# A mixture-of-experts encoder block: another order of GpSimd's work on each tile, and earlier loads and splits

## The edit

In the expert loop, GpSimd's work of a turn is put in another order, and a gather of rows no longer holds the engine until it has landed. In the routing block, the first tile's rows are gathered already, some splits of weights are moved forward, and VectorE's steps are reordered. The mixer's first strips are loaded inside the meta block, into space that no longer overlaps the meta strips; the transposes of the next rows come in pairs. ScalarE runs a Silu of one unused column at the end of a turn.

```diff
@@ expert loop, GpSimd
                 def gather_rows(g):
 ...
                       .then_inc(rows_in, 16)
-                    hold(po, rows_in, g * 16 + 16)
 ...
-                gather_rows(0)
+                hold(po, rows_in, 16)
                 gather_base(-1)
 ...
                 gather_rows(1)
                 with po.Fori(0, total) as g:
-                    hold(po, t_ready, g * 2 + 4)
-                    gather_rows(g + 2)
-                    store_rows(g - 2)
                     store_part(g - 1)
                     deviation(g - 1)
                     hold(po, part_out, g * 16 + 16)
                     gather_base(g)
+                    hold(po, t_ready, g * 2 + 4)
+                    gather_rows(g + 2)
+                    store_rows(g - 2)
@@ expert loop, ScalarE
                         measure(g - 1)
+                        a.activation(unused[:, :], minus_half[:, :], ACT.Silu)
@@ expert loop, VectorE
+                for c in range(weights["done_early"], GC):
+                    split_lo(0, c)
+                evacuate(0)
+                for c in range(GC, 2 * GC):
+                    split_lo(0, c)
                 v.memset(aT_hi[:, :, :].bitcast(FP32), 0.0)
 ...
-                for c in range(2 * GC):
-                    split_lo(0, c)
-                evacuate(0)
 ...
                         with v.If(g == swap):
-                            for c in range(GC):
+                            for c in range(GC - 1):
                                 split_lo(e + 1, c)
 ...
                         evacuate(g * 2 + 2)
+                        with v.If(g == swap):
+                            split_lo(e + 1, GC - 1)
                         normalise(g - 2)
@@ routing block, GpSimd
                 po.wait_ge(got_in, 16)
+                x_at = weights["x_at"]
+                po.wait_ge(first_rows, 1)
+                po.tensor_copy(x_at[:, :], row_index[:, 2:3, 0]).then_inc(weights["x_at_set"], 1)
+                hold(po, weights["x_at_set"], 1)
+                po.indirect_dma_start(out=weights["rows"][:, :], out_offset=None, in_=h1[0:h1.shape[0] // 2, :],
+                                      in_offset=bass.IndirectOffsetOnAxis(ap=x_at[:, 0:1], axis=0))\
+                  .then_inc(weights["rows_in"], 16)
@@ routing block, ScalarE: half of the early high splits ahead of the lists
+                split_hi(range(weights["early"] // 2))
 ...
+                split_hi(range(weights["early"] // 2, weights["early"]))
@@ routing block, VectorE: weigh() and place_rows() earlier, bounds later, and
+                for c in range(weights["done_early"]):
+                    v.wait_ge(weights["hi_ready"], c + 1)
+                    v.tensor_tensor(weights["w_lo"][:, c, :], weights["raw"][:, c, :],
+                                    weights["w_hi"][:, c, :].bitcast(FP32), ALU.subtract)\
+                     .then_inc(weights["lo_ready"], 1)
@@ mixer
-        meta_raw = place([weights + 4 * 4 * D], "meta_raw", [P, META_RAW, D])
+        meta_raw = place([weights], "meta_raw", [P, META_RAW, D])
 ...
+                for s in range(RAW):
+                    for dst, src in strip_dmas(*strips[s], raw[:, s, :]):
+                        sp.dma_start(dst, src).then_inc(raw_in[s], 16)
 ...
-        HX_AT = {WO0 - 1 + i: i for i in range(2 * TILES)}
+        HX_AT = {WO0 + 2 * i: (2 * i, 2 * i + 1) for i in range(TILES)}
```

More of the change, by code:

```diff
@@ L357, in mixer @@
         tp = banks[6:8]
+        raw_in = [sem(f"raw_in{i}") for i in range(RAW)]
         with ExitStack() as c1, nc.Block() as block:
@@ L364, in mixer @@
             gains_in = sem1("gains_in")
-            raw_in = [sem1(f"meta_raw_in{i}") for i in range(META_RAW)]
+            meta_raw_in = [sem1(f"meta_raw_in{i}") for i in range(META_RAW)]
             ln_step, ln_moments, ln_rstd, ln_gained, ln_done = (
@@ L390, in load_strip @@
                     for dst, src in strip_dmas(*meta_strips[n], meta_raw[:, n % META_RAW, :]):
-                        sp.dma_start(dst, src).then_inc(raw_in[n % META_RAW], 16)
+                        sp.dma_start(dst, src).then_inc(meta_raw_in[n % META_RAW], 16)
                 sp.dma_start(hm, t["meta"]).then_inc(meta_in, 16)
@@ L557, in _ @@
                     uses[n % META_RAW] += 16 * len(strip_dmas(kind, i, meta_raw[:, 0, :]))
-                    pe.wait_ge(raw_in[n % META_RAW], uses[n % META_RAW])
+                    pe.wait_ge(meta_raw_in[n % META_RAW], uses[n % META_RAW])
                     if n == 0:
@@ L566, in _ @@
                     mm.then_inc(pj_ready, 1)
-        raw_in = [sem(f"raw_in{i}") for i in range(RAW)]
         x_in = [sem(f"x_in{i}") for i in range(TILES)]
@@ L681, in block_of_loads @@
                             sp.dma_start(xs[:, i1, :], x[bass.ds(nxt * TOK + i1 * P, P), :]).then_inc(x_in[i1], 16)
-                for s in range(ahead):
-                    load_raw(s)
                 block_of_loads(0, True)
@@ L826, in block_of_strips @@
                             take_rows(b, RT_AT[s])
-                        if s in HX_AT:
-                            q = HX_AT[s]
+                        for q in HX_AT.get(s, ()):
                             a.wait_ge(hx_ready, b * 2 * TILES + q + 1)
@@ L1314, in load_expert_chunk, with route @@
     sp.dma_start(dst, expert_chunk(t, e, c)).then_inc(weights["raw_in"][c], 16)
-def route(nc, t, tb, records, keep, weights):
+def route(nc, t, tb, records, h1, keep, weights):
     G, E = t["w_rg"].shape[1], t["w_re"].shape[1]
@@ L1338, in route @@
         upto, first, spare = sb("r_upto", [P, E]), sb("r_first", [P, E]), sb("r_spare", [P, E])
+        start = sb("r_start", [P, E])
         tile_row_f, tile_row = sb("r_tile_row_f", [P, 1]), sb("r_tile_row", [P, 1], I32)
@@ L1351, in route @@
         tile_rows_ready, got_in, turned_up = sem("r_tile_rows_ready"), sem("r_got_in"), sem("r_turned_up")
-        hi_made, lo_made, worth_made, listed_up = (
-            sem("r_hi_made"), sem("r_lo_made"), sem("r_worth_made"), sem("r_listed_up"))
+        hi_made, lo_made, worth_made, listed_up, first_rows = (
+            sem("r_hi_made"), sem("r_lo_made"), sem("r_worth_made"), sem("r_listed_up"), sem("r_first_rows"))
         with nc.Block() as block:
@@ L1377, in _, with split_hi @@
                 po.wait_ge(got_in, 16)
+                x_at = weights["x_at"]
[5 more added lines that the diff above has]
+                  .then_inc(weights["rows_in"], 16)
             @block.scalar
             def _(a):
+                def split_hi(chunks):
+                    for c in chunks:
+                        a.wait_ge(weights["raw_in"][c], 16)
+                        a.activation(weights["w_hi"][:, c, :], weights["raw"][:, c, :], ACT.Copy)\
+                         .then_inc(weights["hi_ready"], 1)
                 a.wait_ge(diff_ready, 1)
                 exponentials(a, r).then_inc(exp_ready, 1)
+                split_hi(range(weights["early"] // 2))
                 for j in range(2 * TILES):
@@ L1409, in _ @@
                 v.memset(row_index[:, 0:2, 2:4], int(NOWHERE))
+                v.wait_ge(exp_ready, 1)
+                weigh(v, link, r, tb)
                 v.wait_ge(counted, 1)
@@ L1423, in _ @@
                 v.tensor_tensor(tile_row[:, :], tile_row_f[:, :], tile_no[:, :], ALU.add).then_inc(tile_rows_ready, 1)
+                link(v.tensor_scalar(start[:, :], first[:, :], float(P), None, ALU.mult))
+                link(v.tensor_tensor(r["earlier"][:, :, :], r["earlier"][:, :, :],
+                                     ranks[:, 0:TILES * E].rearrange("p (t e) -> p t e", e=E), ALU.add))
+                link(place_rows(v, link, r, tb, start))
+                v.tensor_scalar(in_tile_i[:, :], tb["slot"][:, :], P - 1, None, ALU.bitwise_and)
+                link(v.tensor_scalar(tile_of_i[:, :], tb["slot"][:, :], P.bit_length() - 1, None, ALU.arith_shift_right))
+                v.tensor_copy(in_tile[:, :], in_tile_i[:, :])
+                link(v.tensor_copy(tile_of[:, :], tile_of_i[:, :]))
+                for j in range(2 * TILES):
+                    v.tensor_scalar(hot_hi[:, j, :], count_up[:, 0:MT], tile_of[:, j:j + 1], None, ALU.is_equal)\
+                     .then_inc(hi_made, 1)
+                    v.tensor_scalar(hot_lo[:, j, :], count_up[:, :], in_tile[:, j:j + 1], None, ALU.is_equal)\
+                     .then_inc(lo_made, 1)
                 v.tensor_copy(bounds[:, 0, :], first[:, :])
@@ L1449, in _ @@
                 link(v.tensor_scalar(second[:, :], code[:, :], float(SECOND), float(SECOND), ALU.is_ge, ALU.mult))
-                v.tensor_tensor(row_index[:, 2:, 0], code[:, :], second[:, :], ALU.subtract)
+                v.tensor_tensor(row_index[:, 2:, 0], code[:, :], second[:, :], ALU.subtract).then_inc(first_rows, 1)
                 v.tensor_tensor(slot_weight[:, 2:], turned[:, P:P + MT], fresh[:, MT:2 * MT], ALU.add)
@@ L1497, in experts @@
         raw, w_hi, w_lo = weights["raw"], weights["w_hi"], weights["w_lo"]
```

(18 more changed lines are left out.)

## The computation

```python
def reference(x, meta_tokens, ...):
    h = layernorm(concatenate([meta, x]), ln0_g, ln0_b)      # 4096 rows of 1024, and 16 meta rows
    h = layernorm(alpha * h + mixer(h), ln1_g, ln1_b)        # attention and short convolution
    h = layernorm(alpha * h + hier_moe(h), ln2_g, ln2_b)
    return h[:, N_META:]

def hier_moe(h):                                            # 32 experts, 2 for each row
    eid, weight = route(h)                                  # a group, then the best two inside it
    xs = h[rows sorted by expert]
    a = silu(ragged_dot(xs, w_gate)) * ragged_dot(xs, w_up) # 1024 -> 512
    ys = ragged_dot(a, w_down) * weight                     # 512 -> 1024
    return zeros.at[rows].add(ys)
```

## Where the time went without the edit

| what | value |
|---|---|
| median of three runs | 4192.7 us (4191.38 to 4197.42) |
| the profiled execution | 4199.52 us, span 4197.5 us |
| TensorE busy | 4076.5 us, 97% of the span |
| VectorE, ScalarE, GpSimd busy | 2073.1, 1439.2, 744.8 us |
| first expert matmul (TensorE line L1742) | at 2675.5 us |
| row transposes of two tiles in a row | at 3127.49 and 3145.21 us: 17.72 us |
| TensorE's waits from 2690 us on | 26.9 us: 10.3 for `e_xT_lo`, 9.2 for `e_prod`, 2.7 for `e_both`, 2.4 for `e_rows`, 2.3 issue |
| TensorE's wait at the start for `w_slot` | 7.2 us, once |
| TensorE in 2900 to 2920 us | 15.87 us busy, granted clock 0.91 |

### Profiler output for the unedited kernel

How to read it: one execution, slowest core, us unless ns; L and a number is a source line. 1 busy time by engine, 2 the same in 40 slices (tenths; PEclk the granted TensorE clock), 3 DMA queues, 4 the chain that set the end, 5 groups by cost and what they waited for, 6 DMA issues and landing times. The chain is left out here.

```text
span 4197.5 us, 60770 instructions
## 1 busy us (share of the span) xinstructions
PE 4076.5 (97%) x20066; PEld 3395.4 (81%) x20067; DVE 2073.1 (49%) x3202; ACT 1439.2 (34%) x2543; POOL 744.8 (18%) x1020
## 2 busy tenths in 40 slices
PE   8999999999999999999999998699999999999997
PEld 7888888888888888888888887587888888788886
DVE  3554443443443443443443444577656567665664
ACT  2422311311311311311311311366556456555553
POOL 2000010000000001001001001234333333433333
PEclk9999999999999999999999998799999999999998
DMA  8787456456456455456455555676756566665562
GB/s 251 241 306 244 145 202 204 156 198 196 159 199 195 166 200 187 169 197 187 175 197 184 175 197 186 217 254 222 252 187 205 188 219 229 228 211 190 195 218 81
DMA packets 278468, 840.53 MB, mean 200 GB/s; under 512 B 47952, under 2 KB 99408, under 8 KB 226688
## 3 DMA queue, kind: packets, MB, share of 16 engines
q1 hardware_dynamic: 228400, 716.61, 50.2%
q0 software_dynamic: 49936, 121.90, 8.7%
HBM read 717.60 MB, written 178.45 MB: 213 GB/s over the span
## 5 line engine op out<-in xcount | busy, mean ns | idle before, releaser
L1110 PE MATMUL bank<-hT_hi,w_slot 128*128 128x512 f32 x2176 | 862.3, 396 | 8.3 <-DVE w_slot L898 7.2
L1112 PE MATMUL bank<-hT_hi,w_slot 128*128 128x512 f32 x2176 | 848.9, 390 | 0.0
L1111 PE MATMUL bank<-hT_lo,w_slot 128*128 128x512 f32 x2176 | 848.1, 390 | 0.0
L1742 PE MATMUL e_bank<-e_w_hi,e_xT_hi 128*128 128x512 f32 x1312 | 522.7, 398 | 18.2 <-DVE e_xT_lo L1668 15.8
L1744 PE MATMUL e_bank<-e_w_hi,e_xT_lo 128*128 128x512 f32 x1312 | 514.7, 392 | 0.0
L1743 PE MATMUL e_bank<-e_w_lo,e_xT_hi 128*128 128x512 f32 x1312 | 513.9, 392 | 0.0
L1673 DVE TENSOR_TENSOR e_w_lo<-e_raw,e_w_hi 128x1024 fp32r<-128x1024 f32 x384 | 444.1, 1220 | 116.7 <-ACT e_w_hi L1624 116.7
L1110 PEld LDWEIGHTS bank<-hT_hi,w_slot 128*128 128x128 f32 x2176 | 409.0, 188 | 105.8 <-issue 24.6
L1112 PEld LDWEIGHTS bank<-hT_hi,w_slot 128*128 128x128 f32 x2176 | 408.9, 188 | 87.4
L1111 PEld LDWEIGHTS bank<-hT_lo,w_slot 128*128 128x128 f32 x2176 | 409.5, 188 | 81.2
L1624 ACT ACTIVATE e_w_hi<-e_raw 128x1024 fp32r<-128x1024 f32 x376 | 366.2, 1054 | 2.0 <-issue 2.0
(11 more groups left out here) (330 smaller groups left out, 6712.7 us busy)
## 6 DMA issues: line engine op xcount, KB each, us to landing
w_slot<-split_weights SPq DMA_DIRECT2D x353, 1024.0 KB, 4.8
e_raw<-in_w_exp_gate_dram SPq DMA_DIRECT2D x128, 512.0 KB, 6.0
e_raw<-in_w_exp_up_dram SPq DMA_DIRECT2D x128, 512.0 KB, 6.1
e_raw<-in_w_exp_down_dram SPq DMA_DIRECT2D x128, 512.0 KB, 5.4
split_weights<-w_slot SPq DMA_DIRECT2D x50, 1024.0 KB, 5.7
h_rows<-h_rows SPq DMA_DIRECT2D x64, 512.0 KB, 7.7
x_rows<-in_x_dram SPq DMA_DIRECT2D x32, 512.0 KB, 5.5
raw<-in_w_in_dram SPq DMA_DIRECT2D x30, 512.0 KB, 7.2
```

The source lines that it names most:

```text
L1110: pe.matmul(out, hi, x_hi, start=first, stop=False)
L1111: pe.matmul(out, hi, x_lo, start=False, stop=False)
L1112: return pe.matmul(out, lo, x_hi, start=False, stop=last)
L1742: pe.matmul(out_p, hi, x_hi, start=first, stop=False)
```

## A guess before measuring

TensorE was taken to set the expert stage's time; +494, +109 and +146 us, less 27 us of waits already counted, 60 for traffic and 23 of gains, on 4192.7 us gave 4830 us, range 4640 to 5000.

## Measured

The kernel now needs 17.4% more time.

The changed kernel takes 4924.0 us (4914.13 to 4926.65, three runs) against 4192.7 us before, a ratio of 1.1741 (95% interval 1.1721 to 1.1762). The predicted time was 4830 us, with a range of 4640 to 5000.

What follows compares the result with a forecast made beforehand.

Steps and rivals of the forecast that it cites:

- One tile of lookahead is lost, and a ring forms: Expert loop: gathering rows after the next tile's base closes a chain between successive transposes; +494 us over 81 turns.
- The ring's length: Expert loop: one turn from transposes to next transposes takes 23.8 us, 6.1 us more than before.
- The 3.5 us for a turn with splits: Expert loop: VectorE's weight splits delay adding the base; some 3.5 us remain for 31 tiles, +109 us.
- The rows' landing at 5.1 us: Expert loop: the rows' gather lands 5.1 us after it starts, as part of the 23.8 us turn.
- less traffic, -60 us: Expert loop: with a longer turn the transfers have less traffic to share; estimated at -60 us.
- The lower clock, +146 us: Expert loop: TensorE stops in every turn and then runs at granted clock 0.91, losing 1.8 us; +146 us.
- Gains of 23 us elsewhere: Outside the loop: strips loaded ahead save 7.2 us, experts start some 14 us sooner; -23 us with small things.
- Not waiting for the landing helps nothing on this chain: GpSimd's expert loop: no longer standing until the rows' gather lands brings no gain on the closed chain.
- The strongest way to the other side: Expert loop: partial sums taken early enough that rows land within the turn; only the gains stay, 4170 us.

## Review

### Why the prediction was right in its mechanism, and where its terms were off

**The main cause.** GpSimd's new order puts the gather of the rows of tile g+2 behind the store of a partial result and the gather of the base (what the next result is added to) of turn g, and these need the partial sums that TensorE makes after the transposes of tile g+1. There is one buffer for the rows, so the next transposes then wait for the last ones: down product, partial sums, store, its landing, base, gather, landing. That ring takes 27.2 us on average; in the kernel before a turn took 18.2 us (1492.8 us in 82 turns) and TensorE hardly stopped. With only the old order put back into the changed kernel it took 4161.2 us instead of 4924.0; with only the new order put into the kernel before, 4879.0 instead of 4192.7, and TensorE waited 539 us for the rows. No run here had a second buffer for the rows.

**One tile of lookahead is lost, and a ring forms: right.** The prediction said that the gather, put behind the base of the next tile, closes a chain from one tile's transposes to the next; in the kernel before no such chain existed yet, and in the changed one TensorE waits for the rows in 81 turns, 580 us in all. Moving the gather alone ahead of the store's landing and the base shortened the turn from 27.2 to 21.3 us and the kernel to 4441.6 us, as a ring of these parts should.

**The ring's length: 23.8 us in a plain turn, with the clock, the splits and the traffic added apart.** A plain turn is one in which VectorE splits no weights ahead of the partial sums; in 31 turns it does. The terms in the loop came to +662 us; it grew by 722. By part, means over 80 turns:

| part of the turn | predicted, us | measured, us |
|---|---|---|
| transposes to partial store, plain turn, full clock | 9.8 | 9.90, with TensorE kept busy; 11.08 in the changed kernel |
| the same, turn with weight splits | 13.3 | 13.07 |
| store to base (landing and address copy) | 5.6 | 5.29 |
| base to rows' gather | 2.3 | 2.31 |
| gather to the next transposes | 5.1 | 6.18 |
| transposes | 1.0, at full clock | 1.55; 0.97 with TensorE kept busy |

The misses went both ways, and that the sum came near is in part luck. The gather's part was some 90 us too small over the turns; the clock's term was 50 us too large, that of the splits 10; and of the 60 us taken off for less traffic, the way from the store to the base gave 25. The 3.5 us for a turn with splits had been put in without a working; at full clock 3.2 were measured (13.07 - 9.90).

**The rows' landing at 5.1 us, and less traffic, -60 us: the terms that failed.** The mean DMA share of the expert loop did fall, from 0.62 to 0.41, and the partial store's landing from a median of 4.6 to 3.9 us; the way from the store to the base got shorter by only 0.3 us of the 5.6 put in, as GpSimd waits for ScalarE in between (136.6 us in 81 turns) and in 29 of 82 turns waits for no landing after that. But from its issue to the transposes the rows' gather took 1.1 us more than the 5.1 that was put in. The 5.1 us were a median over landings of two sizes. In the changed kernel the 31 gathers of 83 that were in flight together with three or more weight loads landed after 7.7 us on average, the other 52 after 5.2; in the kernel before it was 7.4 us for 31 of 84, and 4.9 for the rest. The mean was 5.8 us there already, and rose to 6.1. So 0.7 of the 1.1 us come from a median put where a mean belongs; for the rest, a gather that lands some 0.3 us later in either group, no run shows the cause. The mean share says nothing about the moment: in the window where a gather was in flight, from 3335 to 3341 us, the DMA engines were busy to 0.93.

**The lower clock, +146 us: right in kind, too large.** After a wait of 7.43 us for the rows TensorE ran at 0.50 of its clock, 1.2 GHz, and from 3319 us on at 1.00 again; in 79 of 81 turns the transposes took 1.57 us, where the kernel before mostly has 1.02. By the Trainium skill, "TensorE: Matmul & The Clock Gate", Part 1, the array's default is the throttled state of half the pulses, which activity releases; the trace agrees, 0.50 after that wait and 1.00 again while the down product ran. Filling the waits with 28 matmuls in each turn that nothing reads brought 96 us. The term had counted every turn alike, 1.8 us; in the 31 turns where VectorE's splits decide when the partial sums come, the way from the transposes to the store is 13.07 us at either clock, and a slower TensorE costs only the longer transposes.

**Gains of 23 us elsewhere, by strips loaded ahead and an earlier start of the experts: not reached.** The first expert matmul did come 13.7 us sooner (2661.8 against 2675.5 us), but the strips loaded ahead left 5.0 us of the 7.2 us wait at the start, and the end after the last transposes grew by 12.6 us. With only the new order put into the kernel before it grew by 10.3. In the changed kernel 6.4 us of it lie ahead of the last addition of a base, where VectorE waits 10.2 us for the store of finished rows that the new order issues behind the gather; for the other 6.2 us no run shows the cause. With the old order and the stand for the landing, all these changes together came to 4190.6 us, no difference from before. In the new order they even cost: 4924.0 against 4879.0 us, some 36 us of it, by the timelines, by one weight split of 1.21 us that was moved, in 31 turns, to a place between the transposes and VectorE's partial sums. In the old order it cost nothing that showed.

**"Not waiting for the landing helps nothing on this chain": right for the new order as far as is known.** There GpSimd stood some 16 us ahead of the partial store anyway (1329.4 us in 81 turns); no run changed the stand alone in the new order. In the old order it is worth 29 us: with that order put back the changed kernel took 4161.2 us without the stand and 4190.6 with it. In the kernel before, GpSimd stood 403 us for these landings, 81 times. The useful half of the change was hidden by the other half.

**The strongest way to the other side, 4170 us with the gains alone, needed the partial sums early enough that the rows still land within a turn as short as before.** They never were: the down product that makes them comes after the transposes that free the buffer, and no turn of the ring was under 23.7 us. With the order undone the kernel lands near that number, at 4161.2 us.

**Why the base has to wait for the store at all.** It reads rows that the partial store may have written. The trace of the changed kernel shows that wait, 0.26 us ahead of the base's address copy at 3329.61 us, and no run here left it out. The Trainium skill, "DMA: Bandwidth & Descriptors", Two DMAs through the same engine are not ordered, has that only the first transfer's semaphore orders a later read behind it.

### What to carry to other kernels

Before reordering an engine that issues transfers, follow one item round: which transfer frees or fills the only buffer, what the other engines must do before the next wait on the list is met, and whether that work itself needs the transfer put behind it. An issue whose own conditions are met early belongs ahead of waits that are met late; taking out a stand for a landing is a change apart from moving the issue, and is to be measured apart. Add a ring's parts with the mean of each, taken apart by what a transfer meets on its way: a median of landings of 4.9 and 7.4 us hides the longer ones, and a mean load does not show them either.

### What was not expected of the hardware

With 2296 matmuls more (28 x 82) the changed kernel ran 96 us faster: TensorE's granted clock in the loop rose from 0.86 to 0.98, and the transposes on the ring took 0.97 instead of 1.55 us. And the gather of rows landed later (5.6 against 5.1 us by the median, 6.1 against 5.8 by the mean) in a loop whose mean DMA share was a third lower: in either kernel 31 gathers had three or more weight loads in flight beside them.
